# Two layers of a latent-token backbone on eight cores: the order of norms, scan, retention outputs and the last projection is rewoven, and the squares of two blocks are taken on VectorE

## The diff under test

- **Start.** `X` block 1 is loaded once the fourth `w_ada` piece is there, `Wstage` behind it, `w_ada` 4 and 5 once `X` block 1 is there. VectorE runs `centre(0)` behind the first block's last `P`.
- **Mix.** The loads of `Wlk` and `Wcq` change places (and their memory). The scan is cut into its 16 steps, which `merge` spreads over the shared stage. The first block's pooling moves ahead of the query compression. In layer 1 the norms of blocks 3 and 4 are spread over three blocks of `k` and `vu`; block 3's `P` move there from the MLP's end.
- **Retention.** The ScalarE and VectorE work on a gate becomes a step of its own, `og`, behind the matmuls `g`. Scores, queries, the previous block's `w`, outputs, gates, variances and `K` stand in a new order.
- **Attention.** `A` steps come every 9 tiles instead of 5. The squares of the MLP's first two blocks are products `X*X` on VectorE (`squares`) instead of activations on ScalarE.
- **MLP.** The last block's `T` and `W` move from the end of attention to the MLP's beginning, merged with the first block's `P`; `W` uses 7 banks in rotation instead of bank 7 alone. `f1`, `f2`, `E`, `A` and `W` rotate over 7 banks instead of 8. The sums `E` stand behind an iteration's matmuls, and a finished block's `P` or final product `F` comes one iteration later.

The core of the diff:

```diff
         if b == 4:
-            main.append(("L", "cq"))
+            main.append(("L", "lk"))
...
-            nrm = [("G", 4, i, "mix") for i in range(4)] if b == 0 else [("E", 4, "mix")] + norm_parts(4, "mix") if b == 1 else []
+            nrm = norm_parts(4, "mix") if b == 2 else []
...
-    out += merge(shared(0) + shared(1) + shared(2), states(4) + [("scan",)])
-    out += shared(3) + shared(4) + shared(5) + [("wc", i, j) for i in range(2) for j in range(2)]
+    folded = [("wc", i, j) for i in range(2) for j in range(2)]
+    out += merge(shared(0) + shared(1), states(4))
+    out += merge(shared(2) + shared(3) + shared(4) + shared(5) + folded, [("scan", i) for i in range(1, NT - 1)])
...
-        scores = [("S", b, cp, par) for cp in range(len(tiles_of(b)) // 2) for par in range(2)]
-        out += merge(scores, queries(nxt) if nxt else [])
-        out += [("o", b, 0), ("o", b, 1)] + [("K", b, h) for h in range(8)] + [("var", b, 0), ("var", b, 1)]
...
+            out += S[0:2] + [Q[0]] + S[2:3] + [Q[2]] + S[3:4] + [Q[1]] + prev[0:2] + [Q[3]] + prev[2:5]
+        else:
+            out += S + prev[0:5]
+        out += [("o", b, 0), ("o", b, 1)] + prev[5:8]
+        if nxt:
+            out += gate(nxt)
...
+        out += [("var", b, 0), ("var", b, 1)]
+        out += [("K", b, h) for h in range(3)]
+        if nxt:
+            out += [("og", nxt, 0), ("og", nxt, 1)]
+        out += [("K", b, h) for h in range(3, 8)]
...
-        elif pieces and c >= 16 and c % 5 == 0:
+        elif pieces and c >= 16 and c % 9 == 0:
             steps.append(pieces.pop(0))
...
-    steps = norm_parts(blocks[0], "mlp")
+    last = blocks[-1]
+    steps = merge([("T", last, 0), ("T", last, 1)] + [("W", last, oc) for oc in range(6)], norm_parts(blocks[0], "mlp"))
...
+        if it == 0:
+            main += [("W", last, 6), ("W", last, 7)]
...
-            other += norm_sums(blocks[it + 2], "mlp")
+            other += [("G", blocks[it + 2], i, "mlp") for i in range(4)]
...
+        if done >= 1:
+            other += [("F", blocks[done - 1], c) for c in range(8)] if final else norm_parts(blocks[done - 1], nm)
+        if done >= 0:
+            other += [("G", blocks[done], i, nm) for i in range(4)]
         steps += merge(main, other)
+        if it + 2 < nb:
+            steps.append(("E", blocks[it + 2], "mlp"))
+        if 0 <= done and (final or done < 3):
+            steps.append(("E", blocks[done], nm))
...
-        if s[0] in ("f1", "f2", "E", "A"):
-            out.append((*s, r % 8))
+        if s[0] in ("f1", "f2", "E", "A", "W"):
+            out.append((*s, r % 7))
...
+        def squares(l, bi, i):
...
+            x2 = X[:, 2 * i:2 * i + 2, t0:t0 + n]
+            tt(sqn[:, 2 * i:2 * i + 2, 0:n], x2, x2, ALU.mult).then_inc(*s.up("dve", ("sq", ("mlp", l), bi, i)))
```

More of the change, by code:

```diff
@@ L125, in mix_plan @@
     out.append(("L", "qg"))
-    def pool(b):
-        return [("pb", b, 0), ("pb", b, 1)]
-    out += pool(qblocks[0])
-    for i, b in enumerate(qblocks):
-        nxt = pool(qblocks[i + 1]) if i + 1 < len(qblocks) else []
-        out += merge([("px", b, oc) for oc in range(8)], nxt)
+    for i in range(1, len(qblocks)):
+        out += means(i)
     out.append(("L", "outr"))
@@ L208, in attention_plan @@
         products(c)
-    steps += side + ahead
-    return units, tiles, steps
+    return units, tiles, steps + ahead
 def mlp_plan(blocks, final):
@@ L509, in mix @@
                     continue
-                if op in ("G", "P", "L", "scan"):
+                if op in ("G", "P", "L", "scan", "og"):
                     continue
@@ L701, in sums, with transposes, projection @@
             rel[b] = [("act", ("ln", nm, bi))]
+        def transposes(l, bi, half):
+            nq = BLK[bi][1] // 128
+            if half == 0:
+                e.wait_ge(*s.at("dve", ("Nb", l, bi)))
+            free(7)
+            for p in range(2):
+                for qt in range(nq):
+                    o = tr(psT[:, (p * nq + qt) * 128:(p * nq + qt + 1) * 128], otok[(bi + 1) % 2][:, qt, (2 * half + p) * 128:(2 * half + p + 1) * 128])
+            o.then_inc(*s.up("pe", ("T", l, bi, half)))
+            rel[7] = [("dve", ("T", l, bi, half))]
+        def projection(l, bi, oc, b):
+            n = BLK[bi][1]
+            if oc == 0:
+                e.wait_ge(*s.at("Woutm", l))
+            free(b)
+            if oc == 0:
+                e.wait_ge(*s.at("dve", ("T", l, bi, 1)))
+            for p in range(4):
+                o = mm(bank(b, 0, 128, 0, n), Wout_m[:, p, oc * 128:(oc + 1) * 128], mixA[:, p, 0:n], p == 0, p == 3)
+            o.then_inc(*s.up("pe", ("W", l, bi, oc)))
+            rel[b] = [("dve", ("W", l, bi, oc))]
         def attention(l):
@@ L778, in mlp @@
             for st in steps:
-                if st[0] == "E":
+                if st[0] == "T":
+                    transposes(l, st[1], st[2])
+                elif st[0] == "W":
+                    projection(l, st[1], st[2], st[3])
+                elif st[0] == "E":
                     sums((st[2], l + 1 if st[2] == "mix" else l), st[1], st[3])
@@ L895, in mix @@
                     continue
-                if op in ("L", "scan", "A"):
+                if op in ("L", "scan", "A", "g"):
                     continue
@@ L1002, in act_program @@
                 elif st[0] == "G":
-                    squares(("mlp", l), st[1], st[2])
+                    last["sq"] = ("norm", ("mlp", l), st[1])
                 elif st[0] == "E":
@@ L1264, in dve_program @@
                         ada_a(0, 1)
-            e.wait_ge(*s.own("dve"))
-            s.up("dve", ("end", ("A", l)), 0)
+                elif st[0] == "G":
+                    squares(l, st[1], st[2])
             jobs, steps = MPLAN[l]
@@ L1370, in mix @@
                         e.tensor_copy(out=Sf[:, tb + 1, :], in_=Sst[tb % 2][:, :]).then_inc(*s.up("pool", ("Sf", l, tb)))
-                elif op == "scan":
-                    e.wait_ge(*s.at("dve", ("scan", l)))
+                elif op == "scan" and st[1] == NT - 2:
+                    e.wait_ge(*s.at("dve", ("scan", l, NT - 2)))
                     e.wait_ge(*s.own("pool"))
```

140 lines of the change are left out of this document (75 added, 65 removed).

## What the kernel has to compute

```
mod = silu(c) @ w_ada[l] + b_ada[l]      # 6 x 1024: shift, scale, gate, twice
hx  = rmsnorm(x) * (1 + scale1) + shift1
p   = hx @ w_in[l]                       # q, k, v, gate of retention; cq, ckv, kpe of attention; u of pooling
ret = silu(g) * head_norm(bidirectional chunked retention of q, k, v)   # 4 heads of 64, chunks of 128
mla = softmax(q k^T) v                   # 8 heads, queries and keys from cq and ckv
pol = (windowed mean of u - u) @ w_pool
x   = x + gate1 * (concat(ret, mla, pol) @ w_out[l])
x   = x + gate2 * (relu(norm(x) @ w_ff1[l])**2 @ w_ff2[l])
```

## The kernel as it stood

| | |
|---|---|
| median of 3 runs | 2566.9 us (2563.33 to 2567.27) |
| profiled execution, time | 2564.58 us |
| its slowest core, span | 2563.0 us (the cores: 2552.0 to 2563.0) |
| TensorE busy | 2086.0 us, 81% |
| VectorE / ScalarE / GpSimd busy | 1198.8 / 1123.7 / 160.2 us |
| mean granted TensorE clock | 0.910 of full speed |

### Profiler output for the unedited kernel

The page is one execution under the profiler, slowest core; times in us unless marked ns, Lnnn a source line. Parts: engine busy times, 40 slices in busy tenths (PEclk is TensorE's granted clock), DMA queues, the critical chain, the costliest instruction groups (busy, mean ns, idle before and its releaser), DMA issues.

```text
span 2563.0 us, 41057 instructions; the slowest of 8 cores (2552.0 to 2563.0 us)
## 1 busy us (share of the span) xinstructions
PE 2086.0 (81%) x14778; PEld 1021.0 (40%) x14778; DVE 1198.8 (47%) x2080; ACT 1123.7 (44%) x1386; POOL 160.2 (6%) x179
## 2 busy tenths in 40 slices
PE   0666876899975799998997768779998669999995
PEld 0232332555542355554543323235554224444442
DVE  2443655222214466664675645542222245665655
ACT  2533334789983411111235222459998441111122
POOL 1010122000000000000000101210000000000000
PEclk9888888999996899998998978889999789999997
DMA  9431203330032144445100212030000402323003
GB/s 175 133 54 34 34 17 60 52 50 2 2 56 45 23 66 67 66 66 83 17 9 0 53 43 42 9 60 2 2 2 1 83 1 34 50 33 50 1 1 131
DMA packets 85952, 109.41 MB, mean 43 GB/s; under 512 B 8128, under 2 KB 62912, under 8 KB 85504
## 3 DMA queue, kind: packets, MB, share of 16 engines
q0 software_dynamic: 67968, 71.05, 18.7%
q1 hardware_dynamic: 17792, 35.75, 4.4%
HBM read 169.18 MB, written 8.39 MB: 69 GB/s over the span
## 4 chain that ended last, share of the span: by engine, by line
PE 67%; ACT 12%; DVE 9%; issue 7%; DMA 5%; DVEq 0%; POOL 0%; ACTq 0%; POOLq 0%; SPq 0%
PE psS L485 44%; PE psT L485 11%; PE psO L485 7%; ACT PT L827 5%; PE psO L741 3%; ACT sqn L827 2%; DVE X L443 2%; DMA wadaA<-w_ada 2%; DVE t L1032 1%; DMA wadaC<-w_ada 1%; DVE tmp L1061 1%; ACT eg L827 1%; DMA rope<-ropeR 1%; DVE tmpn L1061 1%; DMA wadaB<-w_ada 1%
## 5 line engine op out<-in xcount | busy, mean ns | idle before, releaser
L827 ACT ACTIVATE PT<-psS 128x1536 bf16<-128x1536 f32 (+1 forms) x392 | 535.1, 1486 | 62.7 <-PE psS L485 60.0
L485 PE MATMUL psS<-H,W 128*128 128x512 bf16 (+1 forms) x1744 | 378.5, 374 | 20.3 <-ACT H L827 20.3
L485 PE MATMUL psS<-h,W 128*128 128x512 bf16 (+1 forms) x1728 | 375.6, 370 | 1.4 <-ACT rl L827 1.4
L443 DVE SCALAR_TENSOR_TENSOR X<-psS,modT,X 128x512 f32<-128x512 f32 (+1 forms) x506 | 353.0, 718 | 40.8 <-PE psS L485 18.7
L1032 DVE TENSOR_TENSOR h<-rl 128x512 bf16<-128x512 f32 (+1 forms) x288 | 190.4, 663 | 344.0 <-ACT rl L827 344.0
L485 PE MATMUL psS<-qTh,kTm 128*128 128x512 bf16 (+1 forms) x1168 | 320.8, 383 | 34.8 <-ACT PT L827 28.4
L827 ACT ACTIVATE rl<-psS 128x512 f32<-128x512 f32 (+1 forms) x218 | 124.3, 571 | 440.2 <-PE psS L485 434.4
L485 PEld LDWEIGHTS psS<-H,W 128*128 128x128 bf16 x1744 | 174.1, 100 | 214.8 <-issue 34.7
L485 PEld LDWEIGHTS psS<-h,W 128*128 128x128 bf16 x1728 | 169.7, 99 | 186.1 <-issue 5.7
L741 PEld LDWEIGHTS psO<-vaug,PT 128*128 128x128 bf16 x4640 | 192.1, 99 | 116.7 <-issue 47.2
L741 PE MATMUL psO<-vaug,PT 128*128 128x65 bf16 x4640 | 208.5, 195 | 16.2 <-DVE otok L1032 13.0
(11 more groups left out here) (282 smaller groups left out, 2182.7 us busy)
## 6 DMA issues: line engine op xcount, KB each, us to landing
W<-w_ff POOLq DMA_DIRECT2D x32, 1024.0 KB, 10.2
wadaB<-w_ada POOLq DMA_DIRECT2D x12, 1024.0 KB, 15.2
X<-xT SPq DMA_DIRECT2D x4, 2048.0 KB, 30.1
rope<-ropeR SPq DMA_DIRECT2D x16, 512.0 KB, 3.5
outT<-ost SPq DMA_DIRECT2D x32, 256.0 KB, 2.3
wadaC<-w_ada POOLq DMA_DIRECT2D x6, 1024.0 KB, 8.2
wadaA<-w_ada POOLq DMA_DIRECT2D x4, 1024.0 KB, 27.3
rope<-ropeP SPq DMA_DIRECT2D x8, 512.0 KB, 3.7
```

What stands on the lines that cost most here:

```text
L443: return e.scalar_tensor_tensor(out=X[:, oc, t0:t0 + n], in0=src, scalar=mod(l, gvi, oc, 1 if bi == 0 else 0), in1=X[:, oc, t0:t0 + n], op ...
L485: return e.matmul(out, lhsT, rhs, start=start, stop=stop)
L827: return e.activation(out=out, in_=in_, func=func, **kw)
```

## Expected

Mostly TensorE's matmuls were taken to set the time, in places the handing over between engines. The terms sum to 136 us; 2564.6 less 136, plus 2.3 for the median, gives 2431 us, range 2402 to 2468.

## Timing with the edit

New time over old: 0.948, so faster.

The changed kernel is faster: the ratio of its runs to those of the kernel before is **0.948**, 95% interval 0.9457 to 0.9503, which is 133 us of 2567 (6 us either way). The two runs on which this rests took 2431.88 and 2433.4 us; in its other runs the cores of one die (four of the eight cores) were slowed down as a whole, and the median with them in, 2500.72 us, says nothing of the change. The forecast was 2431.

The account below looks back on a forecast made before the run.

Parts of the forecast that it names:

- The start: Start of the kernel: the first block's norm can start earlier; 4 us won, bounds -4 and +10.
- the bytes set the time: Third block's load at the start: if the bytes moved set its arrival, the gain is 0.
- Shared stages: Shared stage of each layer: shorter TensorE waits for `Wlk` and `ckvn`; 15 us won in layer 0, 13 in layer 1.
- Retention: Retention blocks of both layers: no change from the new order, bounds 24 us slower and 20 faster.
- my loss of 3 us a block: Rival in retention: the new order loses 24 us over eight cycles, giving 2455 us; chance 0.17.
- `w_ada`: Attention 0: pieces every nine tiles keep their loads under cover; 13 us won, bounds 11 and 14.
- Squares: Both attentions: squares on VectorE win 8.5 us (layer 0) and 11.5 (layer 1); rival, no gain, 2451 us, chance 0.08.
- The MLPs' beginnings: From the first `W` to the third block's sums: 19 us won in MLP 0 and 21 in MLP 1.
- MLP 0's end: Four norm chains there: one iteration more for each leaves only the last bare; 17 us won, bounds 8 and 22.
- The end: End of the kernel: the last squares start 13 to 15 us earlier; 14 us won, bounds 7 and 17.
- Seven banks: Bank rotation: nothing waits, 0 us; rival, a late bank costs 2.5 us an iteration, 2611 us, chance 0.03.
- three signs that would have made the forecast wrong: Profile after: a retention block above 32 us, an MLP iteration above 14 us, or seams still above 35 us.

Follow-up runs that it names:

- the burst: The changed kernel with the scan's 32 products in one piece behind the second block's keys, as before; ratio 0.9547 to the kernel before.
- the eight-bank run: The changed kernel with f1, f2, the sums, w_ada's matmuls and the last projection rotating over 8 banks instead of 7; 2440.47 and 2438.63 us, ratio 0.949.

## Afterwards

### Why the prediction was right, and where not

- **The time** was right: 2431 forecast, 2432.6 the mean of the two runs. In part that is luck. By the medians, MLP 0 and the norms behind it came out 24.5 us worse than forecast and the start 4; retention came out 13 better, and the shared stages and the attentions together 9.
- **The start** (4 us): wrong. The lead of 3.8 us was there at the third sums, as costed, and at the fifth it was gone (137.72 before, 137.67 after). What I did not follow is the next load. VectorE reaches the first rotation of the keys and waits for its table, which SyncE issues behind the three loads of `X`: 7.33 us in the changed kernel, 2.81 before, and it starts at 96.16 us where it started at 95.56. That fits the case that I had named, the bytes set the time, but for another load than the one I looked at; that it is the bytes is not shown.
```profile
96.16 1.29 DVE L1071 TENSOR_TENSOR t<-psS,rope 128x512 f32<-128x512 f32 x2 [7.33 <-DMA rope<-ropeR]
```
- **Shared stages** (15 and 13): right in mechanism, 17.4 and 16.3 in size by the medians. The scan is half of it, as costed: 8.2 and 9.3 us of these are back with the burst. The rest fits the earlier load of `Wlk`, which no run undid by itself.
- **Retention** (0): wrong for the whole part, right for the block. From gate to gate (slowest cores, layer 0) the third and fourth blocks take 29.3 and 30.3 us, 29.8 and 30.4 before, and the wait at the fourth key that I costed is there with 3.5 us. I had priced only this middle period. At the first block the new order leaves out the projection, which has moved one block later: from the first gate to the second pass 24.3 us instead of 29.2. In layer 1 the stretch from the first `Wqg` to the second block's gate is 21.2 instead of 27.7 us, and a block 28.6 to 29.6 instead of 30.7. At the other end the projection comes back, but costs little there: from the last gate to attention's first scores pass 44.7 and 45.5 us instead of 42.9 and 44.3. (The blocks that have a next one are seven, so my loss of 3 us a block would have been 21 and not 24.)
```profile
355.42 0.60 PE L515 MATMUL psS<-ckvn,Wukv 128*64 128x512 bf16 x1 [3.54 <-ACT kTm L866]
```
- **`w_ada`** (13): right in mechanism, and somewhat small: with the old spacing attention 0 is 15.6 us longer, and my upper bound was 14. **Squares** (8.5 and 11.5): right, 8.6 and 11.5 when undone.
- **The MLPs' beginnings** (19 and 21): right, 19.4 and 21.3 by the medians, 21 and 23 when undone. Most of it is the rotation over banks, 13.5 us in layer 0.
- **MLP 0's end** (17): wrong, about 1 won and 8.5 lost behind it, and the step that failed is "with one iteration more for each, only the last chain is left bare". I counted that an iteration's matmuls (13.8 us) cover a chain, and did not write down ScalarE's own order: eight `H` at 1.32 us and then four squares make 14.4 us in a row, 18.1 us with the relus between them in the second iteration (1297.65 to 1315.71), and the sums stand behind them. So each of three sums waits 6 to 8 us and runs at half clock. With the two exchanged that place takes 525.6 us, 17.9 less than before the change, which is the 17 of the forecast: the idea was right, and the order on ScalarE cost all of it. The other 8.5 us are a term that I had put at nothing: the norms that move into the mix of layer 1 make its first stage longer, 64.3 us instead of 55.8, and with them moved back it takes 55.9.
- **The end** (14): right, 13.3 by the medians, and 12.7 when undone (14 by the time of the kernel).
- **Seven banks**: right, nothing. In the profile MLP 1 runs at clock 0.99 with them, an iteration in 13.8 us:
```profile
1973.00:2384.00 411.00, 405.84 (x1862) 182.91 (x1861) 250.13 (x355) 79.79 (x130) 8.19 (x10) 0.99 0.16 26
```
Over the same stretch of the eight-bank run (1989 to 2390 us) the clock is 1.00. The Trainium skill, "TensorE: Matmul & The Clock Gate", section on psum-queue depth-cycling, tells of a kernel in which cycling through PSUM banks left TensorE short idle times between its groups and the clock went up and down. These traces don't show it: the clock stays up in the steady part, with seven banks and with eight.

None of the three signs that would have made the forecast wrong showed: on the profiled core a retention block takes 30.3 us at most, an iteration 13.8, the seams 26 and 29. But one of the expected signs did not come, the waits for `sqn` at about half. They are 93.5 us of 116.9, and at MLP 0's end they grew from 16.5 to 21.9, where the term of 17 us went wrong. (A small one: a wait of 1.24 us for `wadaC` is left on the profiled core.)

### What to carry to other kernels

When a list of steps is woven, write down for each engine what stands in its own order in one period, and add it up: a chain with slack on TensorE can still be put in a row by ScalarE's queue. Give a price, too, to the place that work is moved into, and not only to the one that it leaves. Put the work that has long been ready (here the squares) ahead of the work that waits for an answer. And price the first and the last block of a software pipeline by themselves; a middle period that stays the same says nothing about them.
